# Six up tiles of a feed-forward step computed for two chunks from one weight load

**Profiler page.** The page is one execution under the profiler, slowest core; times in us unless marked ns, Lnnn a source line. Parts: engine busy times, 40 slices in busy tenths (PEclk is TensorE's granted clock), DMA queues, the critical chain, the costliest instruction groups (busy, mean ns, idle before and its releaser), DMA issues.

```text
span 1445.6 us, 26923 instructions; the slowest of 8 cores (1422.9 to 1445.6 us)
## 1 busy us (share of the span) xinstructions
PE 1417.2 (98%) x7828; PEld 636.1 (44%) x7828; DVE 1002.3 (69%) x1815; ACT 854.9 (59%) x1505; POOL 289.3 (20%) x475
## 2 busy tenths in 40 slices
PE   7899999999999999999999999999999999999998
PEld 3344444454444444444444445444444444444443
DVE  3585676578887689987775537999899866426751
ACT  2122276446877766877778644688888985432210
POOL 2111222312211331311112231121111421101110
PEclk9999999999999999999999999999999999999999
DMA  9999999997898887879999798587895687898887
GB/s 168 171 178 182 183 175 160 163 203 126 132 156 138 151 163 150 134 122 162 172 188 149 135 173 143 99 145 126 132 174 140 112 151 133 144 191 159 143 151 159
DMA packets 63212, 221.75 MB, mean 153 GB/s; under 512 B 7136, under 2 KB 7392, under 8 KB 63072
## 3 DMA queue, kind: packets, MB, share of 16 engines
q0 software_dynamic: 53856, 187.92, 80.3%
q1 hardware_dynamic: 9216, 32.12, 6.6%
HBM read 389.55 MB, written 16.78 MB: 281 GB/s over the span
## 4 chain that ended last, share of the span: by engine, by line
PE 92%; DMA 3%; DVE 1%; issue 1%; POOL 1%; ACT 1%; DVEq 0%; ACTq 0%; POOLq 0%
PE pp L645 21%; PE pp L633 20%; PE pp L661 20%; PE pp L806 8%; PE pp L828 4%; PE pp L855 4%; PE pp L703 3%; PE pp L749 3%; PE pp L771 3%; PE pp L785 2%; PE pp L730 2%; DMA fw<-ffn_up 2%; DMA xs<-x 1%; PE pp L682 1%; DMA fw<-ffn_down 1%
## 5 line engine op out<-in xcount | busy, mean ns | idle before, releaser
L633 PE MATMUL pp<-hT,fw 128*128 128x512 bf16 x1408 | 348.4, 385 | 9.7 <-DMA fw<-ffn_up 6.0
L645 PE MATMUL pp<-hT,fw 128*128 128x512 bf16 x1408 | 347.6, 385 | 0.1
L661 PE MATMUL pp<-gT,fw 128*128 128x512 bf16 x1408 | 328.9, 382 | 1.5 <-DMA fw<-ffn_down 1.5
L984 ACT ACTIVATE R<-pp,wabs 128x512 f32<-128x512 f32 (+3 forms) x304 | 181.3, 635 | 57.2 <-PE pp L750 45.5
L633 PEld LDWEIGHTS pp<-hT,fw 128*128 128x128 bf16 x1408 | 134.3, 99 | 177.6 <-issue 43.0
L645 PEld LDWEIGHTS pp<-hT,fw 128*128 128x128 bf16 x1408 | 134.6, 99 | 168.0 <-issue 31.6
L661 PEld LDWEIGHTS pp<-gT,fw 128*128 128x128 bf16 x1408 | 131.1, 98 | 161.1 <-issue 25.0
L1482 POOL DMA_DIRECT2D fw<-ffn_up x176 | 95.3, 542 | 492.3 <-PE pp L645 395.2
L1321 DVE SCALAR_TENSOR_TENSOR sc<-R,wsgn,sc 128x512 f32<-128x512 f32 (+3 forms) x266 | 177.6, 681 | 19.7 <-ACT R L984 14.8
L1418 DVE TENSOR_TENSOR E<-E,mT 128x1024 bf16<-128x1024 bf16 x136 | 93.3, 697 | 55.9 <-ACT E L1017 51.6
L806 PE MATMUL pp<-hTc,mw 128*128 128x512 bf16 x512 | 122.4, 383 | 0.0
(11 more groups left out here) (202 smaller groups left out, 1861.5 us busy)
## 6 DMA issues: line engine op xcount, KB each, us to landing
fw<-ffn_up POOLq DMA_DIRECT2D x176, 512.0 KB, 8.0
fw<-ffn_down POOLq DMA_DIRECT2D x88, 512.0 KB, 7.7
mw<-mix_w POOLq DMA_DIRECT2D x46, 512.0 KB, 9.9
mw<-mix_w POOLq DMA_DIRECT2D x56, 384.0 KB, 7.9
xs<-x SPq DMA_DIRECT2D x29, 512.0 KB, 9.9
x<-xs SPq DMA_DIRECT2D x16, 512.0 KB, 9.0
out<-xs SPq DMA_DIRECT2D x15, 512.0 KB, 5.9
mw<-mix_w POOLq DMA_DIRECT2D x4, 400.0 KB, 10.7
```

What stands on the lines that cost most here:

```text
L633: mm = e.matmul(bank(b), lhsT=wv[:, c, :], rhs=hT[:, c, :], start=c == 0, stop=c == 7)
L645: mm = e.matmul(bank(b), lhsT=wv[:, c, :], rhs=hT[:, c, :], start=c == 0, stop=c == 7)
L661: mm = e.matmul(bank(b), lhsT=fslot[i % FW_SLOTS][:, q % 16 * 128:q % 16 * 128 + 128], rhs=gT[:, f, :], start=f == 0, stop=f == 21)
L984: e.activation(out=Rr[r % 3][:, 0:n], in_=bank(step[2 + hp], n), func=AF.Relu, scale=wabs[:, t, 2 * j + hp:2 * j + hp + 1]).then_inc(a_s, 1)
```

**Starting point.**

- median of 3 runs: 1434.15 us (1432.16 to 1464.5)
- profiled execution: 1447.15 us, span of its slowest core 1445.6 us
- TensorE (PE) busy: 1417.2 us, 98%
- VectorE (DVE) busy: 1002.3 us, 69%
- ScalarE (ACT) busy: 854.9 us, 59%
- up products, both lines (L633, L645), x2816: 348.4 and 347.6 us busy
- down products (L661), x1408: 328.9 us busy
- loads of up weights: x176, 512 KB each, 8.0 us from issue to landing
- moved by the core's DMA queues: 221.75 MB, mean 153 GB/s

**Task.**

```python
D_MODEL = 1024; BATCH = 8; SEQ = 2048; D_FF = 2816
def swiglu(h, w1, w3, w2):
    return (jax.nn.silu(h @ w1) * (h @ w3)) @ w2

x = x + 0.5 * swiglu(rms_norm(x, ffn1_norm[l]), ffn1_w1[l], ffn1_w3[l], ffn1_w2[l])
h = rms_norm(x, mix_norm[l])
z = h @ w_in[l]
...
y_attn = dsa_attention(q, k, v, qi, ki, wi, topk)   # index scores, top 256 keys of each query, softmax
y_pool = multiscale_pool(u, pool_w[l], pool_b[l], pool_scale[l])
merged = (jax.nn.sigmoid(g_attn) * (y_attn @ proj_attn[l])
          + jax.nn.sigmoid(g_pool) * (y_pool @ proj_pool[l]))
x = x + merged @ w_out[l]
x = x + 0.5 * swiglu(rms_norm(x, ffn2_norm[l]), ffn2_w1[l], ffn2_w3[l], ffn2_w2[l])
```

**Patch.** In block 0, each of the feature tiles 16 to 21 is followed at once by the same tile of block 1, from the same slot, before the slot is loaded anew. Block 1 then computes only its tiles 0 to 15. The number of up loads falls from 176 to 170. Block 1's input lies in `hTc[1]` (a buffer of the mixing part) instead of `hT`, and its six early gated results lie in `above`, a buffer of the search, bitcast to bf16 (the code's second place, in `sc[1]`, is not used with six tiles). The gates for the early loads of x move, and all orders and banks are new.

```diff
-XL_AFTER = {1: (2, 6, 9, 13), 2: (26, 26, 27, 28)}
+XL_AFTER = {1: (5, 8, 11, 13), 2: (30, 30, 31, 32)}
+SHARED = range(16, 22)
...
+TILES = []
+for _b in range(8):
+    for _f in range(NF):
+        if _b != 1 or _f not in SHARED:
+            TILES.append((_b, _f))
+        if _b == 0 and _f in SHARED:
+            TILES.append((1, _f))
+AT = {tile: n for n, tile in enumerate(TILES)}
+FW_LOADS = [(b, j) for b in range(8) for j in range(NF + 11) if b != 1 or j not in SHARED]
+FW_AT = {load: i for i, load in enumerate(FW_LOADS)}
+FW_AT.update({(1, f): FW_AT[0, f] for f in SHARED})
+
+def last_use(b, f):
+    return AT[1, f] if b == 0 and f in SHARED else AT[b, f]
...
+        def up_input(b):
+            return hTc[1] if b == 1 else hT
+
+        def product(b, f):
+            if b != 1 or f not in SHARED:
+                return gT[:, f, :]
+            i = f - SHARED[0]
+            v = above[:, 512 + 256 * i:768 + 256 * i] if i < 6 else sc[1][:, 768 + 256 * (i - 6):1024 + 256 * (i - 6)]
+            return v.bitcast(BF16)
...
-                        mm = e.matmul(bank(b), lhsT=wv[:, c, :], rhs=hT[:, c, :], start=c == 0, stop=c == 7)
+                        mm = e.matmul(bank(b), lhsT=wv[:, c, :], rhs=up_input(fb)[:, c, :], start=c == 0, stop=c == 7)
...
-                    elif j == 0:
-                        e.wait_ge(p_h3, 22 * fb)
+                    elif j == 0 and fb > 1:
+                        e.wait_ge(p_h3, AT[0 if fb == 2 else fb - 1, NF - 1] + 1)
...
+                    if ch == 1 and j == 0:
+                        e.wait_ge(p_h3, 2 * NF)
...
-                            e.wait_ge(p_h3, 22 * fo + o + 1)
+                            e.wait_ge(p_h3, last_use(fo, o) + 1)
...
+                        e.wait_ge(p_h3, 4)
                         e.dma_start(out=poolw, in_=poolw_d.rearrange("c (g d) -> c g d", g=4)).then_inc(d_pw, 16)
```

More of the change, by code:

```diff
@@ L36, with first_of @@
 FIRST = 2
-XL_AFTER = {1: (2, 6, 9, 13), 2: (26, 26, 27, 28)}
+XL_AFTER = {1: (5, 8, 11, 13), 2: (30, 30, 31, 32)}
+SHARED = range(16, 22)
 DOWN = [(0, 4), (4, 8), (8, 12), (12, 16), (16, 20), (20, 22)]
+TILES = []
[11 more added lines that the diff above has]
+    return AT[1, f] if b == 0 and f in SHARED else AT[b, f]
+def first_of(n):
+    b = TILES[n][0]
+    return n == min(AT[b, f] for f in range(NF))
 MIX_COLS = [1600] + [2048] * 6 + [1536] * 16 + [2048] * 10
@@ L93, in ffn @@
         for fb in range(8):
-            for f in range(NF):
-                n = 22 * fb + f
+            first = (0, NF + len(SHARED), 2 * NF)[fb] if fb < 3 else NF * fb
+            for n in range(first, (NF + len(SHARED), 2 * NF)[fb] if fb < 2 else first + NF):
+                b, f = TILES[n]
                 for half in range(2):
[L97 to L100, removed]
+                    need = [("lw", FW_AT[b, f])]
+                    if first_of(n):
+                        need += [("ft", b, j) for j in range(4 * half, 4 * half + 4)]
+                    parts = [("pe", 4 * MM)] + ([("dve", 0.7)] if half and b in RAW else []) + ([("act", 0.6)] if half else [])
                     yield need, ("u1", n, half), parts, None if half else (1, None)
                 for half in range(2):
-                    parts = [("pe", 4 * MM)] + ([("dve", 1.5 if fb in RAW else 0.72)] if half else [])
+                    parts = [("pe", 4 * MM)] + ([("dve", 1.5 if b in RAW else 0.72)] if half else [])
                     yield ([("u1", n - 1, 1)] if n and half == 0 else []), ("u3", n, half), parts, None if half else (1, None)
-                i = 33 * fb + f + FW_SLOTS
-                if i < 264:
+                i = FW_AT[b, f] + FW_SLOTS
+                if n == last_use(b, f) and i < len(FW_LOADS):
                     yield load_fw(i, ("u3", n, 1))
@@ L110, in ffn @@
                     q0, q1 = 22 * dj + f0, 22 * dj + f1 - 1
-                    need = [("lw", 33 * fb + 22 + q1 // 16)]
+                    need = [("lw", FW_AT[fb, 22 + q1 // 16])]
                     if dj + g == 0:
-                        need += [("u3", 22 * fb + 21, 1)]
+                        need += [("u3", AT[fb, 21], 1)]
                     parts = [("pe", (f1 - f0) * MM)] + ([("dve", 0.72)] if g == 5 else [])
                     yield need, ("d", fb, dj, g), parts, None if g else (1, None)
-                    i = 33 * fb + 22 + q0 // 16
-                    if (q1 + 1) // 16 > q0 // 16 and i + FW_SLOTS < 264:
+                    i = FW_AT[fb, 22 + q0 // 16]
+                    if (q1 + 1) // 16 > q0 // 16 and i + FW_SLOTS < len(FW_LOADS):
                         yield load_fw(i + FW_SLOTS, ("d", fb, dj, g))
@@ L138, in ffn_input @@
                 need = [("wo", c, j)] if fb in RAW and k else [("xl", c)] if fb in RAW else [("fr", fb)]
-                need += [("u3", 22 * fb - 1, 1)] if fb else []
+                need += [("u3", AT[0 if fb == 2 else fb - 1, NF - 1], 1)] if fb > 1 else []
                 yield need, ("ft", fb, j), [("dve", 0.73)], None
@@ L145, in mix_in @@
         yield [("tab", 20)], ("tab", 21), [("act", 3.8)], None
-        yield [("u3", 15, 1)], ("xl", 1), [("sp", 0.3)], None
+        yield [("u3", 3, 1)], ("xl", 1), [("sp", 0.3)], None
         for j in range(MW_SLOTS):
@@ L327 @@
     "pe": (
[L328 to L339, removed]
+        "eeeeeeeedeeeeeeeeeeeeeeeeeeeeeeeeeeeeeeeeeeeeeeeeeeeeeeeeeeedeeeeeeeeeeeeeeeeeeeeeeeeeeeeeeeeeeeeeeeeeeeeeeeeeeeeeeeeeeeeeeeeeeeeeeeeeeeeeeeeeeeeeeeee"
@@ new lines @@
+        "eeeeeeeeeeeelegeeeeeeeeeeggggeeeeeeeeeaggeeegegjjeeeejjaageeejheleeejeeeeeaeeajeeeeeejeeaaeeeheeebeeaeeeeeebehebeklheeeeeeeeeebbeodeeeeeeeebkbeeehkeee"
+        "eheeeloeebkekkeeeeheeeeeeeeehhheegkeeekeeeeggggeeeeeeeeeokkggaegejgjjejeeoeejjeegejjeeejjjeeegeeeaaeeeeeeegjjgeeaaeeeeeeejjeeaeejhaeeejgeleeeeeijjeiee"
+        "ejjeieeeeiiejhaeiiiehjiiijihekkiheeejieekkilekiijjeiieijiiiejhjieeiiieiejhjeiekiieihheekhhikkiihiioeeeeliiikkbeeehhebeebkheeekeeeebbhhekdhkeeeehbkbeee"
+        "ekohkleeeehhebekoeeeeeeekhheegeekeekeekeeggggeeheeheeeeeggkaeggjeejkejkeaejjeajjeegeejjgejjeeegeejeejjeeoeegeeeeejjeaeaeejeeeeeeeejjeieaajjeeeeeeejjji"
@@ new lines @@
+        "eeeieeeeeijjeeleeiglaijiieeejjeeeeieeejjheeeideihieeijjjeeeiieeieejhjeeeiekikiekhheeihjeekejheijhkeiiijhekeleikeekjleeikjeeeejejheeihjeiiejheeiiiehjke"
+        "eehkeiikiejeeeeehkeiehheeeekeikeoekhheeeelliekkeekeeeeiheeeeeeeeeeeeeeiebeehheeeeebbeeeeeeeeeekbebkehheeekeekeeeekehheeeeebbeeeehhkeeekedeeeeeheeeoeee"
+        "khhekeekkeelebeeeleeehhekeeehheeeeeekeeeekkeekhheeheeeeeeeeeekekhhegekeheehekeeggggeeeeekkeeokaggeeegejjogjjeejeejggjeajjeajjeeggeeejejjeejeaaejjcjeec"
+        "ajacceejejeejceceecjceccejeejeeceejjeeejjeecjejeecjacicjgeeleljeiicjjeeeiehjeejiheejeejjeeiiejjeeejeiijeeeeiejeehjjeieieikeekeehheeekjheiejjehkeeekhjk"
@@ L340 @@
+        "ihjekekhheejejheklelkeheeieeeejijkeejkkeeeiejihhjeiheeekejheejehkeeiihkkhhkbhhkkijihkkkhhoeklhbbejekehkdeeklbbeeehheeeehekeehkeehkeeeeebbekeeeeehekeke"
+        "eeheheeeeeekceeebheeeeececeeeeeeceeeeeoekeeeechceeeekekhhkcceeeeheehkekelcleekeceekeeccecehheehechheeeekeceoekeekkeekechheecechcekekehhkeecekehheekeeh"
+        "hkcekehhkeekekeecckcoeeeeiiieieeeeieeeiiiiiiiiiiiiiiieeeeeeeeeeedeeeeeeeeeeeeeeeeeeeeeeeeeeeeeeeeeeeeeeeeeeeeeeeeeeeeeeeeeeeeeeeeeeeeeeeeeeeeeeeeeeeee"
         "eeeeeeeeeeeeeeeeeeeeeeeeeeeeeeeeeeeeeeee"
@@ L346 @@
[L346 to L349, removed]
+        "dddddddddEEEEEEEEEEddEEddEddEddEdEEEEEEEEEEEEgEgggggggggEgglEggEagEEgEjjjjEjdjjjgaaEjdhjfjEEfdjEadjafEfjaEjafldfjfEbhEdEbhbffdldafhfbbdfffbbohhgbggogl"
@@ new lines @@
+        "hgggghhgEEhggggEEEgagojjjjjjjojEjjjEgjjjjjEjjjEfjafEjajEfjfjajajfEfgjjEjfEjhjjEjjlaEgafEjjjfjijfEijfEjjfjjahiifhfjjijijhhiEjjEilffjijijjEjifjijfhifjji"
+        "jjhjjfifijhhhdhddodhffldbfhfhdbbfdhdfbbhhfhdbhbholhggggobgghgghghEEgggghhdEEgEagjjjjEjajdjjjjEjajjjgjEjjjjdjjgjjEjjjojdjEfEfjjjEjaafEfjEjEfjjdjjaiajfj"
+        "EjjEjdfdjjjEEjjijEljjjgadijfijfjjEjEfljfjijhjihjdfjjjjiifjjjjjhfiihjhjhjjhjjjihijhjlijfjjjfjljhjjijjhfifhjjihjjfhfdEjEfjhhdEEhodhhEflEfdElfEdfEhfEfbEh"
+        "fhdbEbEEdEbbEdhhEEhhEbEbhEhEhdholghlbgghhghhghhghgghhghEEhggggEEoagEgjojjjjjEjjjjjgjjjjjaEjjjajjjEgjjjjjjjjaEajjjcjjjEajjacfjjjfjjcjEfjfjccEjjfEjfjjjj"
@@ L350 @@
+        "jjjjEcjjfjjjEjjEiccgjjlajjElfjjijfjjjEjjhhjjEjjEjjifjjjjijfjjjEEifjjfjjifjjihhhjjhjjjjhhjjhjijhhjjjjhfhfljljjfjjdjfjjhhjdjhfdjhjfjhjfhhhdhhjjddbhhhohb"
+        "ddjbljhdlbbEEhhEhhhEEfEfbbEEhhhEfEcfEbhEfEfcEfEoEEchhEchhhEEllEcEcchhhhcohhhchchhchhchhchhcoccdddddddddEEEEEEEEEEEEEEEEEEEEEE"
     ),
     "dve": (
-        "nngndnnnndndddddEeEEeefgEEgeEeEdegEeggegEEeEeEgeggEeEdeEeeEgEegEeEggeeEEegEdgeeggdeddegggegdeennnnggnnegegnnegggggggeggggfgegegeeggaagejajjedgjjajjjfe"
-        "ajefjhajddedaaeeafjjjeafeedaafdefkjjeffbeffhedeebhfeefefnnnfbfnkfhehehbhnnnkeghghggenegegghggggggggegegggekeeggaagjgjajjejjjgjjejgjjjejjjfjfjajaefeejj"
@@ L354 @@
[L354 to L357, removed]
@@ L358 @@
```

(92 more changed lines are left out.)

7 lines of the change are left out of this document (removed).

**After the run.** The edit hardly moved the run time (+0.34%).

The changed kernel takes 1438.41 us (median of all six runs, 1437.62 us the fastest), the kernel before 1433.97 us in the same session. The ratio is 1.0034 with a 95% interval of 1.0023 to 1.0045: 0.34% slower, 4 to 5 us, clear of the noise and far within 2%.

What follows compares the result with a forecast made beforehand. The tensor engine, busy 98% of the span, was taken as the bound. Terms of -2.5 (loads removed), -2 (early shortage), +6 (norm wait) and +1 (later mixing) gave about +2 us: 1436 us, range 1424 to 1448 us.

Steps and rivals of the forecast that it cites:

- What TensorE waits at feeds is all that can be won: Whole kernel: TensorE is busy 98% of the span, so only its waits at feeds can be given back; new waits cost.
- the six loads are worth 2 to 3 us: Where the six removed up loads stood, behind 110 us: 3.1 MB less to transfer, relief of 2 to 3 us.
- 1.8 us lost around 145 us: Behind 110 us the engine is seldom short of loads; the loss named there is 1.8 us around 145 us.
- The shortage between 40 and 50 us eases by about 2 us.: Early 3.5 us shortage, at the first part of x: about 2 us less, as this load waits for the fifth product.
- The engine has to wait some 6 us for the second chunk's norm.: Before the seventeenth up product: input ready after about 20 us, products 14 to 17 cover 13 to 14, wait 6 us.
- The 3.5 us for the norm: Second chunk's input: the norm's own estimated share, some 3.5 us, of the about 20 us until it stands.
- the 2.5 us of relief: The -2.5 us in the sum, for the six up loads removed behind 110 us, given as 2 to 3 us.
- Mixing starts 20 us later, 1 us.: Mixing part: starts six products, 20 us, later, leaving VectorE and ScalarE less time to hide search and attention; costs 1 us.

**Why the prediction was right.**

The prediction was 1436 us with a range of 1424 to 1448 us, and a change of about +2 us; measured were 1438.4 us, 4 to 5 us more than before. Time, direction and range held. Its terms held in part, and one step of it missed the larger of the two waits that make the outcome. That the sum still came near is partly luck, as the terms below show.

- **The main cause of the slower time.** Sharing weights with the second chunk makes the second chunk's 2 MB of x and its norm due at once behind the seventeenth up product, in a stretch where the DMA queues are full (busy share 1.04, 197 GB/s from 60 to 70 us). Two things of the new order then come late, one behind the other: the weights of the fourteenth tile, queued behind 0.53 MB of pool and mixing weights that are first used 130 us later (TensorE waits 4.4 us), and the last quarter of x, gated on the thirteenth gated result and 10.7 us in flight (3.0 us more). With both set right and all else of the change kept, the kernel took 1430.3 us, 7.6 us less by the ratios, and was faster than the kernel before (ratio 0.9981). With x alone earlier it took 1434.7 us (1.0012), with the mixing loads alone later 1437.4 us (1.0037).
- **"What TensorE waits at feeds is all that can be won; the six loads are worth 2 to 3 us."** The first half is right. The second was too high: with six loads of the same size put back into the stretch of the sharing the kernel took 1438.2 us, the same as without; there the queues' busy share had just fallen to 0.54. The prediction tied its 2 to 3 us to 1.8 us lost around 145 us in the kernel before. But the six loads stood at 210 to 234 us there, and TensorE waited for no load between 200 and 260 us, which its trace shows without any run. The 1.8 us were a wait for VectorE's sums of another norm (L1175), and the same wait is there in the changed kernel, 1.5 us at 171 us.
- **"The shortage between 40 and 50 us eases by about 2 us."** It went altogether, 49 matmuls in those 10 us for 24, and up to 60 us the changed kernel did 223 matmuls against 199 (means of the cores with full records): 24 times 215 ns is 5 us won, not 2. But x and the mixing weights had only been moved, and a larger shortage came at 60 to 90 us, where 78 to 98 matmuls were done for 136 to 140 in the kernel before.
- **"The engine has to wait some 6 us for the second chunk's norm."** The chain was read rightly: gate after 13 results, 10 us in flight, squares, sums, matmul, scalings. The wait came out at 3.0 us, because TensorE had already been held up by 4.4 us in front of it; with that first wait removed it was 7.5 us. The 3.5 us for the norm came from no row. The trace has x landing at 76.7 us and the first scaling at 84.3 us, 7.6 us. And it was the sum matmul inside the fifteenth product that waited, and not yet the first product of the second chunk, from which the 6 us were counted. With the sum matmul one tile later the kernel took 1439.0 us and waited 4.0 us at that product, so the place of this matmul is not what costs.
- **The step that missed** is that this was taken as the only new wait. The new order also moves GpSimd's first loads for the mixing part, which its lists of letters show, and they were not looked at: pool weights and the first piece from 22 to 51 us, the second piece from 26 to 75 us (and the third from 151 down to 84 us). The first two, in front of the fourteenth tile's weights, made the 4.4 us. The sum came near the measured time because its errors went both ways: 6 us were booked for what cost more (idle time and lost clock between 60 and 98 us are 10.4 us, mean over the cores, and in the kernel before 0.4 to 3.1 us), and the 2.5 us of relief did not come, but the early gain was 5 us and not 2.
- **The clock.** On every core the granted clock went to half, the lower of its two levels (1.2 of 2.4 GHz), for 3.4 or 6.8 us right behind the 4.4 us wait, and on three of the eight again behind the second; the fourteenth tile's first eight matmuls took 3.49 us in place of 1.89 us. This was no term of the sum, and it is 2.7 us of the 10.4 us. The Trainium skill says in "TensorE: Matmul & The Clock Gate", section "What's actually happening", that the clock has just these two levels and falls to the lower one when the engine has been idle; the changed kernel's trace agrees, with 0.5 and 1.0 as the only shares granted in the records of its eight cores. The records of cores 0 to 3 of the kernel before also hold a share of 0.8125, for 4 to 9 us at a time, so the two levels are not all that is recorded here. With both waits shortened the clock was 1.00 from 60 to 90 us on all eight cores.
- **"Mixing starts 20 us later, 1 us."** It starts 24 to 30 us later (at 174 to 181 us for 149 to 153 us). The loss behind the first 150 us of matmul work grew by 2.5 us, as idle times mostly under 1 us each. It is the same within 0.5 us in the kernels with x or the mixing loads moved, so neither of these makes it. Which part of the change does was not tried; that it is the shorter mixing stretch is not shown.
